# Split attention with near works set between wide works

### What is the reference?

```python
A_PATTERNS = ((128, 1), (512, 4), (2048, 16))

def dilated_band_attention(q, k, v, window, dilation):
    """Centred dilated window: query t attends t + j*dilation, |j| <= window/(2*dilation).
    q, k, v: (B, S, H, Dh). Returns out (B, S, H, Dh) and log-sum-exp (B, S, H)."""
    b, s, h, dh = q.shape
    r = window // (2 * dilation)
    blk = r
    L = s // dilation
    nb = -(-L // blk)
    lp = nb * blk

    def residue(t):
        return t.reshape(b, L, dilation, h, dh).transpose(0, 2, 1, 3, 4)

    qr = jnp.pad(residue(q), ((0, 0), (0, 0), (0, lp - L), (0, 0), (0, 0)))
    qr = qr.reshape(b, dilation, nb, blk, h, dh)

    def band(t):
        tp = jnp.pad(residue(t), ((0, 0), (0, 0), (blk, lp - L + blk), (0, 0), (0, 0)))
        tp = tp.reshape(b, dilation, nb + 2, blk, h, dh)
        return jnp.concatenate([tp[:, :, 0:nb], tp[:, :, 1:nb + 1], tp[:, :, 2:nb + 2]], axis=3)

    kb, vb = band(k), band(v)
    scores = jnp.einsum('bdnqhc,bdnkhc->bdnhqk', qr, kb).astype(jnp.float32) * (dh ** -0.5)
    qi = jnp.arange(blk)[:, None]
    ki = jnp.arange(3 * blk)[None, :]
    in_band = jnp.abs(ki - blk - qi) <= r
    kpos = jnp.arange(nb)[:, None] * blk - blk + jnp.arange(3 * blk)[None, :]
    valid = in_band[None] & ((kpos >= 0) & (kpos < L))[:, None, :]
    scores = jnp.where(valid[None, None, :, None], scores, NEG_INF)
    lse = jax.nn.logsumexp(scores, axis=-1)
    p = jnp.exp(scores - lse[..., None])
    out = jnp.einsum('bdnhqk,bdnkhc->bdnqhc', p.astype(v.dtype), vb)
    out = out.reshape(b, dilation, lp, h, dh)[:, :, :L].transpose(0, 2, 1, 3, 4).reshape(b, s, h, dh)
    lse = lse.transpose(0, 1, 2, 4, 3).reshape(b, dilation, lp, h)[:, :, :L]
    lse = lse.transpose(0, 2, 1, 3).reshape(b, s, h)
    return out, lse

def dilated_mixture(q, k, v):
    results = [dilated_band_attention(q, k, v, w, d) for (w, d) in A_PATTERNS]
    outs = jnp.stack([o for (o, _) in results], axis=0)
    lses = jnp.stack([l for (_, l) in results], axis=0)
    wts = jax.nn.softmax(lses, axis=0)
    return jnp.einsum('pbsh,pbshc->bshc', wts.astype(q.dtype), outs)

def mixer_even(h, pos, w_in, gmlp_norm, w_s, b_s, w_out):
    ...
    a_out = dilated_mixture(q, k, v).reshape(b, s, A_WIDTH)
    ...
    return jnp.concatenate([a_out, g_out], axis=-1) @ w_out
```

### Which lines change?

The order of the works becomes: six wide works, then a wide and a near work in turn 18 times, then the six near works that are left. Each engine keeps its program order within a step; indices that relied on all near works coming last are worked out from the new list. The wide statistics of a pair are moved once its four wide works are done: two DMAs write them to `g_scratch` in DRAM, and when they have landed one DMA reads them back by token. Values are numbered as blocks by first use, each block takes the slot whose last use comes first, and the queue on SP takes value loads and statistics in the order in which they can begin.

```diff
...
     st = c.at("softmax_stats", stats_kb + 1.5, [P, 4, 4, 2, 2])
     spare = lambda k: ag[:, k, A_WIDTH:D]
     near_out, near_part, wide_part = [[spare(k), spare(k + 1)] for k in (0, 2, 4)]
+    own = lambda a, i: a[part(i) % 2]
     wide_out = lambda p: vz[:, :, p * P:(p + 1) * P]
     half = [slice(0, 64), slice(64, 128)]
-    WIDE = 4 * PAIRS
-    N = 2 * WIDE
-    near = lambda i: i >= WIDE
-    pair = lambda i: (i % WIDE) // 4
-    tiles = lambda i: (2 * (i % 4), 2 * (i % 4) + 1)
+    LEAD = 6
+    wides, near_ones = ([(kind, p, j) for p in range(PAIRS) for j in range(4)] for kind in (0, 1))
+    works = wides[:LEAD] + [w for two in zip(wides[LEAD:], near_ones) for w in two] + near_ones[-LEAD:]
+    N = len(works)
+    number = {w: i for i, w in enumerate(works)}
+    near = lambda i: works[i][0] == 1
+    pair = lambda i: works[i][1]
+    part = lambda i: works[i][2]
+    tiles = lambda i: (2 * part(i), 2 * part(i) + 1)
+    nears = [i for i in range(N) if near(i)]
     first_key = lambda t: min(max(P * t - 64, 0), S - 256)
     kind_of = lambda t: 0 if t == 0 else 2 if t == TILES - 1 else 1
 
     ring = []
     for i in range(N):
-        ring += ([("out", i - 2)] if i - 2 >= WIDE else []) + [(i, 0), (i, 1)]
+        ring += ([("out", i - 2)] if i >= 2 and near(i - 2) else []) + [(i, 0), (i, 1)]
     ring += [("out", N - 2), ("out", N - 1)]
     place = {entry: g for g, entry in enumerate(ring)}
     owner = lambda e: "out" if e[0] == "out" else "act" if e[1] == 0 or near(e[0]) else "dve"
     taken = [sum(1 for e in ring[:g + 1] if owner(e) == owner(entry)) for g, entry in enumerate(ring)]
-    by_act = lambda i: 2 * (i + 1) - min(i + 1, WIDE)
-    by_dve = lambda i: min(i + 1, WIDE)
-    outs = lambda i: max(0, i - WIDE)
-
-    slot_of = lambda i: pair(i) if not near(i) else PAIRS + (i - WIDE) // 2
-    last_use = lambda n: 4 * n + 4 if n < PAIRS else WIDE + 2 * (n - PAIRS) + 2
-    loads_of = lambda n: 2 if n < PAIRS else 8
-    landed = lambda n: 16 * sum(loads_of(k) for k in range(n % SLOTS, n + 1, SLOTS))
+    by_dve = lambda i: sum(1 for v in range(i + 1) if not near(v))
+    by_act = lambda i: 2 * (i + 1) - by_dve(i)
+    outs = lambda i: sum(1 for v in nears if v < i)
+    two_before = lambda i: sorted(v for v in nears if v < i)[-2] if outs(i) >= 2 else None
+
+    blocks = []
+    for i in range(N):
+        b = (1, pair(i), part(i) // 2) if near(i) else (0, pair(i), 0)
+        if b not in blocks:
+            blocks.append(b)
+    slot_of = lambda i: blocks.index((1, pair(i), part(i) // 2) if near(i) else (0, pair(i), 0))
+    last_use = lambda n: max(i for i in range(N) if slot_of(i) == n) + 1
+    loads_of = lambda n: 2 if blocks[n][0] == 0 else 8
+    place_of, holder = [], {}
+    for n in range(len(blocks)):
+        k = min(range(SLOTS), key=lambda k: last_use(holder[k]) if k in holder else k - SLOTS)
+        place_of.append((k, holder.get(k)))
+        holder[k] = n
+    landed = lambda n: 16 * sum(loads_of(k) for k in range(n + 1) if place_of[k][0] == place_of[n][0])
+    begun = [(0 if place_of[n][1] is None else last_use(place_of[n][1]), "values", n) for n in range(len(blocks))]
+    begun += [(number[0, p, 3], "stats", p) for p in range(PAIRS)]
+    begun.sort(key=lambda x: x[0])
     rows = dram["h_scratch"]
-    stats_at = lambda i: wide_st[:, i % 4, :, pair(i)]
+    stats_at = lambda i: wide_st[:, part(i), :, pair(i)]
 
...
         values_loaded = (values_0, values_1, values_2)
 
         @block.sync
         def _(sp):
             def load_values(n):
-                if n >= SLOTS:
-                    sp.wait_ge(weighted, last_use(n - SLOTS))
-                to, sem = v_b[:, n % SLOTS], values_loaded[n % SLOTS]
-                if n < PAIRS:
+                slot, held = place_of[n]
+                if held is not None:
+                    sp.wait_ge(weighted, last_use(held))
+                to, sem = v_b[:, slot], values_loaded[slot]
+                kind, p, q = blocks[n]
+                if kind == 0:
                     for h in (0, 1):
-                        source = rows[512 * h:512 * h + 512, n * P:(n + 1) * P].rearrange("(j r) d -> j r d", r=4)
+                        source = rows[512 * h:512 * h + 512, p * P:(p + 1) * P].rearrange("(j r) d -> j r d", r=4)
                         sp.dma_start(to.rearrange("p (r h) d -> p r h d", h=2)[:, :, h], source).then_inc(sem, 16)
                     return
-                p, t0 = (n - PAIRS) // 2, 4 * ((n - PAIRS) % 2)
+                t0 = 4 * q
                 for t in range(t0, t0 + 4):
                     keys = rows[first_key(t):first_key(t) + 256, p * P:(p + 1) * P]
                     for r in (0, 1):
                         sp.dma_start(to[half[r], 2 * (t - t0):2 * (t - t0) + 2],
                                      keys.rearrange("(m c r) d -> r m c d", c=2, r=2)[r]).then_inc(sem, 16)
 
-            def move_stats(p0, p1):
-                sp.wait_ge(probs_ready, 16 * p1)
-                for r in range(4):
-                    for b in range(4):
-                        sp.dma_start(near_st[r:P:4, b:TILES:4, p0:p1].rearrange("i h p a k -> i h (p a k)"),
-                                     wide_st[32 * b:32 * b + 32, r, :, p0:p1].rearrange("i h p a k -> i h (p a k)"))\
-                          .then_inc(stats_moved, 16)
+            def move_stats(p):
+                kept = dram["g_scratch"][:, 4 * p:4 * p + 4]
+                sp.wait_ge(probs_ready, 4 * number[0, p, 3] + 4)
+                for h in (0, 1):
+                    sp.dma_start(kept[512 * h:512 * h + 512].rearrange("(j r) k -> j r k", r=4),
+                                 wide_st[:, :, h, p].rearrange("j r a k -> j r (a k)")).then_inc(stats_kept, 16)
+                sp.wait_ge(stats_kept, 32 * (p + 1))
+                sp.dma_start(near_st[:, :, p].rearrange("q t a k -> q t (a k)"),
+                             kept.rearrange("(t q) k -> q t k", q=P)).then_inc(stats_moved, 16)
 
             sp.dma_start(bias[:], dram["const_even_bias"]).then_inc(bias_loaded, 16)
-            for n in range(PAIRS):
-                load_values(n)
-            for n in range(PAIRS, PAIRS + 2):
-                load_values(n)
-            move_stats(0, PAIRS - 1)
-            load_values(PAIRS + 2)
-            move_stats(PAIRS - 1, PAIRS)
-            for n in range(PAIRS + 3, 3 * PAIRS):
-                load_values(n)
+            for _, kind, n in begun:
+                if kind == "values":
+                    load_values(n)
+                else:
+                    move_stats(n)
             sp.wait_ge(bias_loaded, 16)
 
         @block.tensor
...
 
             def weigh(i):
                 n = slot_of(i)
-                pe.wait_ge(values_loaded[n % SLOTS], landed(n))
+                pe.wait_ge(values_loaded[place_of[n][0]], landed(n))
                 pe.wait_ge(act_turned, by_act(i))
                 pe.wait_ge(dve_turned, by_dve(i))
                 if i >= 1:
                     pe.wait_ge(out_copied, i)
                 for u in (0, 1):
                     for ch in (0, 1):
-                        v = v_b[:, n % SLOTS, (4 * (i % 2) + 2 * u if near(i) else 2 * (i % 4)) + ch]
+                        v = v_b[:, place_of[n][0], (4 * (part(i) % 2) + 2 * u if near(i) else 2 * part(i)) + ch]
                         for a in (0, 1):
                             last = pe.matmul(ps[half[a], 7, u * P:(u + 1) * P], v[:, half[a]], pt_b[:, u, a, ch],
                                              start=(ch == 0), stop=(ch == 1))
...
                     scores(i + 1)
                 if i >= 1:
                     weigh(i - 1)
-                if i - 2 >= WIDE:
+                if i >= 2 and near(i - 2):
                     turn_out(i - 2)
                 turn(i)
             turn_out(N - 2)
...
                     dve.wait_ge(bias_loaded, 16)
                 ts = tiles(i)
                 if near(i):
-                    dve.wait_ge(stats_moved, 16 * (16 if pair(i) < PAIRS - 1 else 32))
+                    dve.wait_ge(stats_moved, 16 * (pair(i) + 1))
                     step(dve.tensor_copy(s_b[:, i % 2, :, :, 0], near_st[:, ts[0]:ts[0] + 2, pair(i), :, 0]))
                 for u, t in enumerate(ts):
                     for a in (0, 1):
...
```

More of the change, by code:

```diff
@@ L1053, in dilated_attention @@
+    begun += [(number[0, p, 3], "stats", p) for p in range(PAIRS)]
+    begun.sort(key=lambda x: x[0])
     rows = dram["h_scratch"]
-    stats_at = lambda i: wide_st[:, i % 4, :, pair(i)]
+    stats_at = lambda i: wide_st[:, part(i), :, pair(i)]
     with stage(nc, "scores_ready", "scores_taken", "probs_ready", "ring_turned", "act_turned", "dve_turned", "weighted",
                "out_copied", "out_taken", "out_written", "bias_loaded", "values_loaded_0", "values_loaded_1",
-               "values_loaded_2", "stats_moved", "dve_step") as (
+               "values_loaded_2", "stats_kept", "stats_moved", "dve_step") as (
@@ L1059, in dilated_attention @@
```

(28 more changed lines are left out.)

### Where does the old version spend its time?

How to read it: one execution, slowest core, us unless ns; L and a number is a source line. 1 busy time by engine, 2 the same in 40 slices (tenths; PEclk the granted TensorE clock), 3 DMA queues, 4 the chain that set the end, 5 groups by cost and what they waited for, 6 DMA issues and landing times. The chain is left out here.

```text
span 4488.8 us, 79700 instructions
## 1 busy us (share of the span) xinstructions
PE 3936.9 (88%) x33254; PEld 3264.9 (73%) x33254; DVE 2672.7 (60%) x4519; ACT 1717.9 (38%) x3011; POOL 356.2 (8%) x443
## 2 busy tenths in 40 slices
PE   6998787997899988799478999989999587999997
PEld 5887666876786766687366877778888466888886
DVE  3246648874675554888355114668777643665656
ACT  3037525763464542577346112223222122222222
POOL 0000101210000000121000000033333001000000
PEclk9999998998999999899689999969999798999998
DMA  3111339982000023998300211000000220111111
GB/s 105 43 58 40 112 147 361 396 327 93 13 2 1 1 81 146 361 396 330 126 21 20 94 47 53 21 9 3 3 3 4 100 113 28 57 38 57 38 47 43
DMA packets 169777, 441.98 MB, mean 98 GB/s; under 512 B 25188, under 2 KB 79340, under 8 KB 144844
## 3 DMA queue, kind: packets, MB, share of 16 engines
q1 hardware_dynamic: 160204, 403.32, 23.6%
q0 software_dynamic: 9216, 33.56, 2.9%
HBM read 383.27 MB, written 53.48 MB: 97 GB/s over the span
## 5 line engine op out<-in xcount | busy, mean ns | idle before, releaser
L562 PE MATMUL psum<-weight_parts,h_parts 128*128 128x512 f32 (+2 forms) x2880 | 598.4, 370 | 28.5 <-DVE h_parts L725 16.3
L562 PEld LDWEIGHTS psum<-weight_parts,h_parts 128*128 128x128 f32 x2880 | 506.4, 191 | 114.8 <-DVE weight_parts L710 12.8
L1817 DVE TENSOR_TENSOR weight_parts<-weights_raw,weight_parts 128x2048 fp32r<-128x2048 f32 x192 | 431.7, 2289 | 69.0 <-ACT weight_parts L1786 67.8
L1786 ACT ACTIVATE weight_parts<-weights_raw 128x2048 fp32r<-128x2048 f32 x192 | 360.3, 1919 | 97.5 <-DMA weights_raw<-in_moe_w_up 39.2
L1723 PE MATMUL psum<-weight_parts,picked_parts 128*128 128x512 f32 x1536 | 363.3, 396 | 10.3 <-DVE picked_parts L1804 10.3
L2290 PE MATMUL psum<-h_parts,up_parts 128*128 128x512 f32 x1536 | 355.6, 393 | 11.0 <-DVE up_parts L2365 11.0
L2306 PE MATMUL psum<-down_parts,hidden_parts 128*128 128x512 f32 x1536 | 353.6, 391 | 6.7 <-DVE down_parts L2370 6.7
L2290 PEld LDWEIGHTS psum<-h_parts,up_parts 128*128 128x128 f32 x1536 | 291.4, 190 | 72.8 <-DVE up_parts L2365 11.8
L1723 PEld LDWEIGHTS psum<-weight_parts,picked_parts 128*128 128x128 f32 x1536 | 289.9, 190 | 74.2 <-DVE picked_parts L1804 14.0
L710 DVE TENSOR_TENSOR weight_parts<-weights_raw,weight_parts 128x2048 fp32r<-128x2048 f32 (+2 forms) x48 | 100.7, 2098 | 407.9 <-ACT weight_parts L617 407.9
L2306 PEld LDWEIGHTS psum<-down_parts,hidden_parts 128*128 128x128 f32 x1536 | 290.0, 189 | 67.9 <-DVE down_parts L2370 7.1
(11 more groups left out here) (478 smaller groups left out, 7162.5 us busy)
## 6 DMA issues: line engine op xcount, KB each, us to landing
weights_raw<-in_moe_w_gate SPq DMA_DIRECT2D x64, 1024.0 KB, 13.7
weights_raw<-in_moe_w_up SPq DMA_DIRECT2D x64, 1024.0 KB, 13.9
weights_raw<-in_moe_w_down SPq DMA_DIRECT2D x64, 1024.0 KB, 12.8
w_ada<-in_w_ada SPq DMA_DIRECT2D x12, 2048.0 KB, 8.7
up_raw<-in_w_mlp_up SPq DMA_DIRECT2D x16, 1024.0 KB, 7.3
down_raw<-in_w_mlp_down SPq DMA_DIRECT2D x16, 1024.0 KB, 5.1
weights_raw<-in_even_w_in SPq DMA_DIRECT2D x10, 1024.0 KB, 5.1
weights_raw<-in_w_in SPq DMA_DIRECT2D x10, 1024.0 KB, 5.6
```

Of the source, the lines that this page charges most:

```text
L562: last = pe.matmul(ps[:, t, 0:width(n)], cols[:, i, KP * h + k, t * P:(t + 1) * P], part[:, n % 2, j, k, 0:width(n)], start=(h == 0 and m ...
L1786: act.activation(part[:, n % PART_SLOTS, 0], raw[:, n % RAW_SLOTS], ACT.Copy).then_inc(high, 1)
L1817: dve.tensor_tensor(part[:, n % PART_SLOTS, 1], raw[:, n % RAW_SLOTS], part[:, n % PART_SLOTS, 0].bitcast(F32), ALU.subtract).then_inc(low, 1)
```

### How long did it take before?

| what | value |
|---|---|
| time, median of 3 runs (lowest, highest) | 4486.77 us (4484.8, 4496.17) |
| profiled execution: time, span | 4490.58 us, 4488.8 us |
| granted PE clock over the span | 0.935 |
| busy share of the span: PE, DVE, ACT, POOL | 88%, 60%, 38%, 8% |
| exponentials of wide works, first to last start | 315.6 to 399.9 us |
| exponentials of near works, first to last start | 409.6 to 503.2 us |
| granted PE clock 340 to 400 us, 400 to 412 us, 440 to 500 us | 1.00, 0.87, 1.00 |
| two transpose copies of a near work on ACT (L1192) | 1.06 us |
| 15 value loads of near works, one row of the timeline of the SP queue (L1079) | 10.28 us |
| a value load of a near work (64 KB), issue to landing | 2.4 us |

### What was predicted before the run?

It took PE to bound wide works and DVE near works, with no one engine limiting throughout. 8 us for the removed wait less 1 for alternation gave about 7 us gained of 4487: 4479.5 us, range 4469 to 4492.

### What happened to the run time?

The edit hardly moved the run time (-0.25%).

| | before | changed |
|---|---|---|
| time, median of 16 runs (lowest, highest) | 4488.85 us (4480.44, 4498.04) | 4479.87 us (4469.39, 4486.99) |
| ratio to before, 95% interval | | 0.9975 (0.9965 to 0.9985) |
| span of the profiled execution | 4488.8 us | 4483.5 us |
| stage: first row minimum to last addition on POOL | 315.2 to 511.3: 196.1 us | 314.6 to 504.4: 189.8 us |

The times say 7 to 16 us less, the stage in the two traces 6.3 us less.

What follows compares the result with a forecast made beforehand.

Steps and rivals of the forecast that it cites:

- the slow restart: After the gap between wide and near works, PE restarts at a lower clock; counted within the gain of about 8 us.
- The wait is taken off the path: Between wide and near works, DVE's 8.6 us wait for statistics goes, as they are requested later; worth about 8 us.
- Whose statistics were waited for: Between the two halves, DVE's 8.6 us wait was said to last until the last pair's statistics had landed.
- Alternation of wide and near works: In the 18 wide-near pairs, engines keeping order one work ahead were expected to cancel any gain: 0 to 2 us lost.
- ring of 7.7 us: Per pair, wide exponentials and near copies on ACT, then product and transposes on PE, before the next scores: 7.7 us.
- PE as the limit: In the wide-near pairs, PE alone would take 7.05 us in place of 7.62, 10 us over 18 pairs; time 4469 us.
- Late values as the way to slower: Value loads of most of ten later near blocks come 2 to 3 us late: 4505 us; chance of slower overall 0.10.

Runs made afterwards that it cites:

- the first comparison: The changed kernel, nothing further altered, measured against the kernel before: median 4479.87 us, ratio 0.9975 (0.9965 to 0.9985).
- the second: The changed kernel again, unaltered, against the kernel before, on one chip beside the version with all wide works first: ratio 0.9989 (0.9974 to 1.0004), stage 189.0 us.

### Why was the prediction right, and where it was not?

The forecast was 4479.5 us, a gain of 7 us: 8 us for a wait that is taken away, less 1 us that setting near works between wide ones was expected to lose. The kernel took 4479.87 us, ratio 0.9975 (0.9965 to 0.9985), and the stage that the change touches, from the first row minimum of a wide work to the last addition on POOL, became 6.3 us shorter in the traces. That the time came within 0.4 us of the forecast is luck: the kernel before had a median of 4486.77 us in the three runs that the forecast started from and 4488.85 us in the sixteen beside the changed kernel, so the gain was 9.0 us by the medians.

The main cause: before the change DVE stood still for 8.6 us between the wide and the near works, until statistics had landed that were held up in the SP queue, and the new order asks for them long after they are there. With the old order kept and only the statistics DMAs issued ahead of one block of value loads, the stage fell from 196.1 to 188.0 us, 8.1 us, which is more than the change gained. About 7 us of it are the earlier start (the first near work began at 401.9 in place of 408.9); from there to the last addition it took 101.3 us in place of 102.4, and this 1.1 us fits the slow restart, which the prediction named. After the gap PE ran at a lower granted clock, 0.89 over 400 to 430 us against 1.00 there after the change and with the early statistics; the first product with the values took 1.97 us, where 1.09 us is usual. Of the two levels, 1.2 and 2.4 GHz, that stretch had some of the lower, after PE had been without work for 8.6 us.

Point by point:

- *The wait is taken off the path, about 8 us.* Right in size: 8.1 us with the early statistics, 8.4 and 9.5 us with all wide works first and the rest of the change kept.
- *Whose statistics were waited for.* Wrong. The prediction said those of the last pair of heads, which are complete only after the last wide work. The trace shows those of the first five pairs: 16 DMAs, at a median of 0.61 us each, that left only at 397.19 us because they stood behind two near blocks' value loads in the SP queue. The last pair's left from 419.78 us, after DVE had gone on at 408.9. So the wait was one of queue order, not of data: with nothing but their place in the queue changed, the same DMAs left at 387.24 us and the wait was gone. The prediction's reading would send one to the order of the works for a cure that the order of the queue has too.
- *Alternation of wide and near works gains nothing, a loss of 0 to 2 us, from a ring of 7.7 us: the next wide work's exponentials, then the near work's two copies on ACT, then product and transposes on PE before the next wide scores.* The mechanism was right, the loss a little over its range. A pair, one wide and one near work, took 7.76 us, against 3.65 + 3.97 = 7.62 for the works apart, and 18 pairs of 0.14 us more make 2.5 us, where the sum took 1. With all wide works first the stage was 2.1 and 2.4 us shorter. That the ring runs through ACT's order was shown by moving two copies ahead of half of the exponentials: 7.41 us a pair, stage 5.5 us shorter. ACT did not take a copy whose input was ready ahead of an exponential that stood before it: the four transposes of the first copy were done by about 406.8 us, and the exponential before it started at 407.21. This is what the Trainium skill, "PSUM — Partial Sum Buffer", section "Engine vs sequencer instructions", states: the ScalarE queue is strict FIFO. The trace agrees: the copies began at 407.70 us, when that exponential ended.
- *PE as the limit would be the best case, 7.05 us a pair and 4469 us in all.* Not reached even with the copies moved: PE was busy 28.8 of 30 us, and 0.29 us of idle time was left in each pair ahead of the wide product.
- *Late values as the way to slower.* They were in time in the changed kernel: no wait of its stage ended on a value load. The danger was real: with the new order but the statistics moved between SBUF tiles by 16 DMAs a pair of heads, PE waited 2.2 us for values four times and the stage took 199.9 us, longer than before.

The Trainium skill, "Perfetto Trace Analysis", section "Optimization Strategy", states that where the most-contended engine changes over time, interleaving the regimes may improve performance. This case has such regimes, PE full in one half (30.00 of 30 us) and DVE nearly so in the other (28.06), and here interleaving did not pay: PE's work in a pair is 7.1 us (27.4 of 30 us busy), yet the pair takes 7.76, and the stage is 2.1 and 2.4 us longer than without interleaving.

What stays open: the times gave the changed kernel a gain of 7 to 16 us in the first comparison, of 4.9 us (ratio 0.9989, an interval that includes none) in the second. The stage's 6.3 and 7.1 us lie between. Outside the stage two traces of one kernel differ by 29 us, so the times cannot settle what the change is worth beyond the stage.

### What carries over to other kernels?

Before reordering work to close a gap, read which DMAs it waited for and what stood ahead of them in their queue: here one line in the issue order was worth at least as much as the whole reordering (8.1 us of the stage against 6.3 and 7.1). When two kinds of work with different full engines are interleaved, do not add up busy times; follow the ring from one engine's queue to the next in program order, because an engine that runs one work ahead will put the next work's long steps in front of this work's short ones. If no engine is full afterwards, move the short step that others wait for ahead of the long one.

### What did the runs show of the hardware?

The DVE step on 128x4 elements (L1254 before, L1274 after) took 0.16 us in two of the 24 near works, when POOL had nothing to do (413.35 and 419.27 us before the change, with POOL's first addition at 423.95), and 0.71 to 0.73 us in the others. Timeline of the changed kernel:

```profile
407.31 0.74 POOL L1316 TENSOR_TENSOR mix_rows<-mix_rows 128x256 f32<-128x256 f32 x1 [7.02 <-DVE mix_rows L1292]
407.34 0.73 DVE L1274 TENSOR_TENSOR softmax_stats<-softmax_stats 128x4 f32<-128x4 f32 x1
```

It starts just after POOL's addition and ends with it. The Trainium skill, "SBUF — State Buffer", section "Who interferes with whom", states that a DVE instruction with two SBUF inputs contends with a GpSimd instruction that reads SBUF, and calls the shared port pair "an exclusive lock"; the trace agrees, with 0.57 us lost in a step of 0.16. It happened in both orders of the works, 16.4 us in 24 steps each time, so it explains no difference here.
